# Input norm and attention in one block, with eight row buffers, the first head pair projected beside the gate scalars, and the first delta-rule weights loaded in the last pair

## The diff under test

The norm and the attention become one block. There are nine row buffers (eight of 128 rows and one of meta rows), laid into regions of one arena that attention uses later, so all rows are loaded without waiting for a store. One over the deviation is made with ScalarE's Sqrt and VectorE's reciprocal. The first attention weights are loaded between the rows, the first two pieces of pair 0 stand between the transposes, and the other six after the gate projection, with the gate chain's transposes between them. The bias tiles of pair 0 are filled during the norm. VectorE still does the gate tables and then the masks of pair 0's bias before the first scores. The delta rule's first two weight matrices go to a buffer of their own and are loaded while attention finishes. The functions moved from the old attention block are otherwise as they were.

```diff
+    keep["w_head"] = keep["gdn_scalars"].enter_context(nc.sbuf_tensor("w_head", [P, 2, DC, P], F32))
+    w_head = keep["w_head"]
...
+        X_AT = (F_VT2 + 17 * P + D, F_S, F_S + D, F_S + 2 * D, F_S + 3 * D, F_BIAS + 4 * BIAS_W, F_BIAS + 4 * BIAS_W + D,
+                F_BIAS + 4 * BIAS_W + 2 * D, F_VT2 + 17 * P)
+        x = [flat(at, D) for at in X_AT]
+        wg = flat(F_PTM, DC * P).rearrange("p (c n) -> p c n", c=DC)
...
+            def weights(p):
+                if p == 1:
+                    sp.wait_ge(g_dve, 11)
+                if p >= 2:
+                    sp.wait_ge(proj, NP * (p - 1))
...
+            def load(u):
+                sp.dma_start(x[u], io["x"][P * (u - 1):P * u, :]).then_inc(x_in[u], 16)
+            def store(u):
+                sp.wait_ge(normed_x, u + 1)
+                sp.dma_start(io["xn"][P * (u - 1):P * u, :], x[u]).then_inc(xn_out, 16)
...
+            load(2)
             sp.dma_start(con[:, :], io["const"]).then_inc(const_in, 16)
             sp.dma_start(colv[:, :], io["cols"]).then_inc(const_in, 16)
-            load(0, 2)
-            load(0, 3)
+            for u in (3, 4, 5, 6):
+                load(u)
+            weights(0)
+            load(7)
+            load(8)
             sp.dma_start(wg[:, :, :], io["w_gates"]).then_inc(gate_in, 16)
...
-            with sp.Fori(0, TT // B - 1) as i:
-                for k in range(0, B, 2):
-                    store(i, k)
-                    store(i, k + 1)
-                    for n in (k, k + 1):
-                        meet(sp, xn_out[n], 16 * i + 16, met)
-                        meet(sp, turned, 2 * (B * i + n) + 4, met)
-                        load(i + 1, n)
-            for k in range(B):
-                store(TT // B - 1, k)
-            flat = io["rows"].rearrange("q s h d k t -> (q s h d k t)")
...
+            for u in range(1, STEPS):
+                store(u)
+            bias_load(sp, 0, 0)
...
+            sp.wait_ge(g_act, 7)
+            weights(1)
             for d in range(2):
...
+            bias_load(sp, 1, 0)
+            for p in range(NPAIR):
+                if p + 2 < NPAIR:
+                    weights(p + 2)
+                    bias_load(sp, p + 2, 0)
+                if p == NPAIR - 1:
+                    for m in range(2):
+                        sp.dma_start(w_head[:, m, :, :], io["w_gdn"][0, :, m, :, :]).then_inc(w_head_in, 16)
+                out(p)
+            for k in range(2):
+                sp.wait_ge(ona_out[k], 16 * NPAIR // 2)
             sp.wait_ge(rows_out, 16 * 6)
-            for k in range(B):
-                sp.wait_ge(xn_out[k], 16 * (TT // B))
+            sp.wait_ge(xn_out, 16 * TT)
+            sp.wait_ge(w_head_in, 32)
...
+        @block.gpsimd
+        def _(g):
+            def clear_bias(k):
+                g.memset(bias[:, k, :, :].rearrange("p c n -> p (c n)"), -BIG).then_inc(bias_zero[k], 1)
+                g.wait_ge(bias_zero[k], 1)
+                for kind in (0, 1, 3):
+                    ins = g.memset(bias[:, k, :, BIAS_AT[kind]:BIAS_AT[kind] + META], 0.0)
+                ins.then_inc(bias_zero[k], 1)
+            clear_bias(0)
+            g.memset(qb[:, :, :, :].rearrange("p k b q -> p (k b q)"), 0.0).then_inc(q_zero, 1)
+            bias_load(g, 0, 1)
+            g.wait_ge(xn_out, 16 * TT)
+            g.wait_ge(turned_x, 2 * STEPS)
+            clear_bias(1)
+            for p in range(1, NPAIR):
+                bias_load(g, p, 1)
...
+            def piece(p, i, half):
+                m, a, n = PIECES[i]
+                e = NP * p + i
+                if p == 0 and i < 2:
+                    pe.wait_ge(h_dve, 4 * (4, 6)[i])
+                    pe.wait_ge(h_act, 4 * (4, 6)[i])
+                if half == 0:
+                    if i == 0:
...
+            pe.wait_ge(const_in, 32)
+            for u in range(STEPS):
+                unit(u)
+                if u in (4, 5):
+                    piece(0, 0, u - 4)
+                if u in (6, 7):
+                    piece(0, 1, u - 6)
+            gates()
+            for i in range(2, NP):
+                piece(0, i, 0)
+                piece(0, i, 1)
+                if i >= 3:
+                    turn_v(0, i - 3)
+                if i in (4, 5):
+                    turn_rows(i - 4)
+                if i == 6:
+                    turn_rows(2)
+            ends_of()
+            pe.wait_ge(g_dve, 14)
+            for n in range(NB + LAG + 2):
+                if n < NB:
+                    score(n)
+                if LAG <= n < NB + LAG:
+                    turn_p(n - LAG)
+                if n >= LAG + 4 and (n - LAG) % 4 == 0:
+                    values((n - LAG) // 4 - 1)
+                p, t = n // N_BLK + 1, n % N_BLK
+                if p < NPAIR:
...
+            def scale_of(u, num):
+                n = P if u else META
+                act.wait_ge(stat, 3 * (u + num))
+                act.activation(mv[0:n, u:u + num, 2:3], mv[0:n, u:u + num, 1:2], ACT.Sqrt, bias=C("eps")[0:n, 0:1]).then_inc(std_d, num)
...
+            act.wait_ge(const_in, 32)
+            scale_of(0, 1)
+            scale_of(1, 2)
+            spread(0)
+            for u in range(1, STEPS, 2):
+                if u + 2 < STEPS:
+                    scale_of(u + 2, 2)
+                spread(u)
+                spread(u + 1)
+                if u in (5, 7):
+                    piece(0, (u - 5) // 2)
+            act.activation(nega, V("alog"), ACT.Exp).then_inc(g_act, 1)
+            act.wait_ge(g_dve, 4)
+            act.activation(mag, mag, ACT.Exp, scale=-1.0).then_inc(g_act, 1)
+            act.wait_ge(g_act, 2)
+            act.activation(mag, mag, ACT.Ln, bias=1.0).then_inc(g_act, 1)
+            piece(0, 2)
+            act.wait_ge(g_dve, 7)
+            act.wait_ge(zeroed, 2)
+            for p in (64, 96):
+                act.activation(rows[p:p + 32, p - 64:p - 64 + META], soft[p:p + 32, 0:META], ACT.Exp).then_inc(g_act, 1)
+                act.activation(rows[p:p + 32, P:GW], soft[p:p + 32, META:L], ACT.Exp).then_inc(g_act, 1)
+            for i in range(3, NP):
...
+            def inverse_x(u, num):
+                n = P if u else META
+                v.wait_ge(std_d, u + num)
+                v.reciprocal(mv[0:n, u:u + num, 3:4], mv[0:n, u:u + num, 2:3]).then_inc(inv_x, num)
...
-                        for n in (k + 2, k + 3):
-                            stats_of(B * i + n + 1, n % B, P, i + 1 + n // B)
-                    for n in (k, k + 1):
-                        norm(B * i + n + 1, n, P, 2 * (B * i + k) + 6)
-                    for n in (k, k + 1):
-                        spread(B * i + n + 1, P)
-            stats_of(0, B, META, 1)
-            stats_of(1, 0, P, 1)
-            stats_of(2, 1, P, 1)
-            norm(0, B, META, 2)
+            stats_of(0)
+            stats_of(1)
+            stats_of(2)
+            inverse_x(0, 1)
+            norm_x(0, 1)
             v.wait_ge(const_in, 32)
-            spread(0, META)
-            with v.Fori(0, TT // B - 1) as i:
-                pairs(i, True)
-            pairs(TT // B - 1, False)
+            spread(0)
+            for u in range(1, STEPS, 2):
+                if u + 2 < STEPS:
+                    stats_of(u + 2)
+                    stats_of(u + 3)
+                inverse_x(u, 2)
+                norm_x(u, u + 2)
+                norm_x(u + 1, u + 2)
+                spread(u)
+                spread(u + 1)
...
+def neighbourhood(nc, io, keep):
+    pass
...
-        w = sb("w_head", [P, 2, DC, P])
+        w = keep["w_head"]
...
                          flat[GH * 2 * SEQ:GH * 2 * SEQ + TT * P].unsqueeze(0).to_broadcast([64, TT * P])).then_inc(short_in, 16)
-            weights(*order[0])
-            weights(*order[1])
             sent = 2
...
                     use(n)
-                    if k == 0:
-                        pe.wait_ge(w_in[ld % 2], 16 * (ld // 2) + 16)
+                    if k == 0 and ld >= 2:
+                        pe.wait_ge(w_in[ld % 2], 16 * (ld // 2))
```

More of the change, by code:

```diff
@@ L159, in makers @@
     return sb, ps, sem
+N_BLK = 16
+STRIP = (0, 8, 24, GRID_W - 32)
+KEY_ROW = (0, 0, 4, 8)
+KEY_ROWS = (8, 12, 12, 8)
+WINDOW = 32
+SPAN = META + 12 * WINDOW
+BIAS_AT = (0, META + 8 * WINDOW, META + 8 * WINDOW, 2 * META + 20 * WINDOW)
+BIAS_W = 3 * META + 28 * WINDOW
+LAG = 3
+F_W, F_QB, F_KT, F_VT, F_VTM, F_VT2, F_BIAS = 0, 6144, 10240, 12320, 14368, 14384, 18736
+F_S, F_PT, F_PTM, F_ON, F_ROWS, F_COLR, F_SMALL = 26288, 27888, 30960, 31984, 34032, 35184, 36336
+FRONT = 36900
 def input_norm(nc, io, keep):
@@ L180, in input_norm @@
         GW = STEPS * P
[L182 to L203, removed]
@@ new lines, in input_norm @@
+        vTm = flat(F_VTM, META)
+        vt = flat(F_VT2, 2 * (1 + N_BLK) * P).rearrange("p (k j c) -> p k j c", k=2, c=P)
+        bias = flat(F_BIAS, 8 * BIAS_W).rearrange("p (k c n) -> p k c n", k=2, c=4)
+        s_ = flat(F_S, 4 * SPAN).rearrange("p (k n) -> p k n", k=4)
```

(150 more changed lines are left out.)

266 lines of the change are left out of this document (46 added, 220 removed).

## The program it belongs to

```python
h = layer_norm(concatenate([meta, x]), ln0_g, ln0_b)           # 1040 x 1024
(na_q, na_k, na_v, g_q, g_k, g_v, g_z,
 a_f, a_b, b_f, b_b, gate_na, gate_gdn) = split(h @ w_in, offsets)
# attention: each row attends to 16 meta keys and an 8 x 16 window of the 16 x 64 grid
s = concatenate([q @ k_meta.T, where(col_mask, q @ k_win.T + bias, -inf)]) * scale_of_qk
o_na = softmax(s) @ v
# delta rule, forward and backward: its scalars are
g    = -exp(a_log) * softplus(a + dt_bias)                     # then summed within chunks
beta = sigmoid(b)
o_gdn = gated_deltanet(g_q, g_k, g_v, g_z, g, beta, ...)
x = layer_norm(alpha * h + token_mixer(h), ln1_g, ln1_b)
x = layer_norm(alpha * x + hierarchical_moe(x), ln2_g, ln2_b)
```

## The kernel as it stood

| what | value |
|---|---|
| median of three runs | 2564.54 us (2564.3 to 2568.77) |
| the profiled execution | 2572.74 us, span 2571.0 us |
| TensorE busy in the span | 2289.4 us (89%) |
| norm block: last copy into hT ends | 52.91 us |
| norm block: last VectorE instruction ends | 100.15 us |
| attention block: first transfer issued | 101.01 us |
| attention block: last copy of its output ends | 426.56 us |
| delta block: first transfer issued | 430.26 us |
| granted TensorE clock, 60 to 70 us and 110 to 120 us | 1.00 and 0.94 |
| granted TensorE clock, 80 to 110 us and 430 to 440 us | 0.50 |

### Its profile

The page is one execution under the profiler, slowest core; times in us unless marked ns, Lnnn a source line. Parts: engine busy times, 40 slices in busy tenths (PEclk is TensorE's granted clock), DMA queues, the critical chain, the costliest instruction groups (busy, mean ns, idle before and its releaser), DMA issues. The chain is left out here.

```text
span 2571.0 us, 26451 instructions
## 1 busy us (share of the span) xinstructions
PE 2289.4 (89%) x9088; PEld 1406.7 (55%) x9088; DVE 1144.2 (45%) x2201; ACT 703.5 (27%) x1774; POOL 762.6 (30%) x812
## 2 busy tenths in 40 slices
PE   4599997888999999999997756999999979999987
PEld 3366665566666666666666632444444444444443
DVE  5334443568776777676766520002111342111116
ACT  4133332343444444444444320000000001111110
POOL 0443300044544555445455410002020311231110
PEclk9799998999999999999998977999999979999999
DMA  4242101101010101010101015222122527998845
GB/s 187 46 79 58 34 1 54 41 21 42 26 50 25 50 26 50 25 50 25 50 26 31 21 54 215 84 74 74 46 77 90 208 76 284 336 331 305 320 170 200
DMA packets 100825, 254.47 MB, mean 99 GB/s; under 512 B 42800, under 2 KB 62576, under 8 KB 87120
## 3 DMA queue, kind: packets, MB, share of 16 engines
q1 hardware_dynamic: 84160, 232.71, 26.0%
q0 software_dynamic: 16528, 20.00, 2.6%
HBM read 234.72 MB, written 36.80 MB: 106 GB/s over the span
## 5 line engine op out<-in xcount | busy, mean ns | idle before, releaser
L956 PE MATMUL gdn_bank<-hT,gdn_w_head 128*128 128x347 f32 (+2 forms) x1408 | 494.3, 497 | 14.5 <-DMA gdn_w_head<-in_w_gdn 10.8
L956 PEld LDWEIGHTS gdn_bank<-hT,gdn_w_head 128*128 128x128 f32 x1408 | 266.6, 198 | 171.3 <-issue 63.7
L2221 PE MATMUL tail_bank<-tail_arena 128*128 128x512 f32 x544 | 243.3, 601 | 2.2 <-DVE tail_arena L1957 1.2
L1529 POOL TENSOR_TENSOR gdn_inverse_T_side<-gdn_inverse_T,con 128x512 f32<-128x512 f32 x96 | 158.8, 1657 | 253.4 <-DVE gdn_inverse_T L1415 195.5
L2071 PE MATMUL tail_bank<-hT,tail_arena 128*128 128x512 f32 x512 | 223.9, 595 | 0.0
L1520 POOL TENSOR_TENSOR gdn_M_level_T<-gdn_M_T,con 128x512 f32<-128x512 f32 x112 | 159.8, 1428 | 135.0 <-DVE gdn_M_T L1384 106.6
L567 PE MATMUL na_bank<-hT,na_w_qkv 128*128 128x347 f32 (+5 forms) x512 | 177.4, 493 | 13.9 <-DMA na_w_qkv<-in_w_na 13.9
L2221 PEld LDWEIGHTS tail_bank<-tail_arena 128*128 128x128 f32 x544 | 102.2, 193 | 119.6 <-issue 119.6
L2071 PEld LDWEIGHTS tail_bank<-hT,tail_arena 128*128 128x128 f32 x512 | 97.6, 191 | 120.9 <-issue 120.9
L1814 DVE SCALAR_TENSOR_TENSOR tail_arena<-tail_arena,tail_bank 128x512 f32<-128x512 f32 x32 | 20.6, 684 | 298.6 <-PE tail_bank L2089 298.6
L1028 PE MATMUL gdn_bank<-gdn_inverse_side,gdn_M_level_T 128*128 128x128 f32 x768 | 101.1, 283 | 38.2 <-issue 21.3
(11 more groups left out here) (348 smaller groups left out, 3789.7 us busy)
## 6 DMA issues: line engine op xcount, KB each, us to landing
tail_arena<-in_w_gate_up SPq DMA_DIRECT2D x34, 2048.0 KB, 8.6
tail_arena<-in_w_down SPq DMA_DIRECT2D x34, 1024.0 KB, 11.7
gdn_w_head<-in_w_gdn SPq DMA_DIRECT2D x32, 512.0 KB, 4.0
tail_arena<-in_w_merge SPq DMA_DIRECT2D x16, 1024.0 KB, 5.1
tail_arena<-in_w_merge SPq DMA_DIRECT2D x16, 768.0 KB, 4.3
gdn_decay_rows<-s_rows SPq DMA_DIRECT2D x8, 1024.0 KB, 5.2
gdn_decay_tiles<-s_rows SPq DMA_DIRECT2D x128, 64.0 KB, 3.4
tail_arena<-s_y SPq DMA_DIRECT2D x8, 1024.0 KB, 11.7
```

The costliest lines, as they stand in the source:

```text
L956: ins = pe.matmul(abank(n)[:, 0:hi - lo], w[:, ld % 2, c, :], hT[:, c, lo:hi], start=(c == 0), stop=(c == DC - 1))
L1529: g.tensor_tensor(et[:, bs, :], ft[:, h % 2, bs, :], four(side(k)), ALU.mult).then_inc(et_d, 1)
L2221: ins = pe.matmul(bank[2 + b % 2][:, :], xT[:, b % 2, c, :], w_up[b % RING][:, c, :], start=(c == 0), stop=(c == DC - 1))
```

## A guess before measuring

Between hT's last row and attention's first score, chains were taken to bound the kernel, not TensorE's work. 34 us at the first score plus 6 us in the delta block gave 40 us, so 2524 us, range 2513 to 2537 us.

## Timing with the edit

Faster: a run takes 1.7% less time than it did.

The changed kernel takes 2522.93 us (median of four runs, 2518.36 to 2527.07) against 2566.65 us: 43.7 us less, a ratio of 0.9827 with a 95% interval of 0.9803 to 0.9852. Both kernels run 9088 matmuls, and TensorE is busy for 2280.3 us against 2289.4 us. So 9.1 of the 47.6 us are shorter busy time for the same work, and the rest is idle time that went. In the kernel before, TensorE was busy for 4.4 us between 72 and 107 us.

What follows compares the result with a forecast made beforehand.

Steps and rivals of the forecast that it cites:

- hT complete at about 53 us as before: Norm's transposes: hT finished at about 53 us; unhindered loads and missing Ln/Exp table switches are spent on two pieces, about 9 us.
- Gate projection 19.2 us: After hT, the gate projection takes its 19.2 us, to 72 us.
- Six pieces 36 us, plus 5 us for the gate chain's transposes: After the gate projection: 45.4 less 9 us, about 36 us, plus 5 us for the gate chain's transposes and sums.
- The first score: Start of attention: scores may begin near 113.5 us, before the loss to VectorE's tables and masks is counted.
- Tables and masks cost some 5 us of stall: At the first scores: VectorE has 6.4 us of tables and 4.65 us of masks, TensorE about 6 us of work.
- 34 us were predicted: Front of attention: the first score in effect moves from 153 to about 119 us, 34 us earlier.
- First delta projection 6 us sooner: Start of the delta block: first projection need not wait for its weights, 436.43 becomes about 430.5 us, 6 us more.
- All later work is only shifted: Behind the changed places: all later work is shifted in time, not changed.
- sum of 40 us: Whole kernel: the predicted gains sum to 40 us, so about 2524 us.
- The strongest way to the other side: Bias transfers slow rows and masks, new engine order holds TensorE back over 10 us per pair: about 2575 us; slower 0.03.

Runs made afterwards that it cites:

- run 9088: Not a label of a run: the text says that both kernels, before and changed, run 9088 matmuls.

## Afterwards

### Why the prediction was right in its total, and where its steps missed

The main cause of the 43.7 us is that TensorE's projection of the first head pair (45.4 us) no longer stands behind the gate chain but beside it. At the fourth score of attention, where both kernels do the same work, the changed kernel is 42.5 us ahead (119.22 us against 161.71 us). With all eight pieces put back behind the chain it was 25.4 us later there (144.66 us) and took 2543.05 us instead of 2522.93 us. So 25.4 of the 42.5 us are overlap: six pieces over the chain of softplus, scans and transposes (15.3 us when they alone were put back), two pieces between the transposes of the rows (11.7 us when they alone were put back). The other 17.0 us come from the rest of the change together. hT was complete 4.8 us earlier. From the end of the gate projection to the first score it took 13.4 us less, where before the tables, a barrier and the first weights stood ahead of the pieces (13.9 us from TensorE's last sum of the chain to the first piece, against nothing in that kernel). The gate projection itself was 1.2 us longer there. Which part of the change brought hT's 4.8 us was not tested by itself. By the traces the changed kernel was 1.2 us ahead at the transposes of the first tile of 128 rows, and VectorE, which before waited 3.2 us for rows, waited for none; whether Sqrt in place of Exp and Ln has a share in it stays open.

In the total, the overlap shows with less precision: the medians differ by 20.1 us (2543.05 us against 2522.93 us) and the spans by 17.8 us, as the unchanged blocks behind attention took 6.3 us less in the trace of the kernel with the eight pieces put back.

The prediction's steps, one by one:

- **hT complete at about 53 us as before: missed.** It was complete at 48.1 us. The prediction let two pieces (9 us of TensorE work) eat up what unhindered loads would win. They ate nothing: with these pieces moved away, hT was complete at 48.8 us, and in the kernel with all eight behind the chain at 48.1 us. TensorE waited up to 4.7 us for VectorE between the transposes when no pieces stood there, and a tile's transposes took 1.04 to 1.10 us right behind a half piece, where they took 2.0 us after idling.
- **Gate projection 19.2 us: 1.6 us too long.** It took 17.6 us.
- **Six pieces 36 us, plus 5 us for the gate chain's transposes: 3.7 us too long.** From the gate projection's end to the first score it took 37.3 us. The 9 us subtracted for the two moved pieces were counted at full clock, but before, these two ran until the copy of the second at 118.51 us, 10.8 us, behind a stretch in which the granted clock was 0.50; so six pieces are 34.6 us. The transposes and sums put between the pieces added 2.7 us with their waits, not 5 us.
- **The first score thus came at 103.0 us, not 113.5 us.**
- **Tables and masks cost some 5 us of stall: right for the wait, and the clock behind it was left out.** TensorE waited 5.2 us, and the stretch behind the wait had a granted clock of 0.66. With the masks moved into a gap of VectorE the wait was 0.4 us and the clock 1.00, and the way from the first to the fourth score was 9.4 us instead of 16.2 us: 6.8 us. The net of these steps was 42.5 us where 34 us were predicted.
- **First delta projection 6 us sooner: right.** It follows the last attention store by 3.97 us instead of 9.84 us; with the weights loaded late again it was 9.47 us. In the total it does not show: with the weights loaded late the median of five runs was 2520.52 us, 2.4 us less than the changed kernel's.
- **All later work is only shifted: right within what can be seen.** The changed kernel was 49.9 us ahead at the first delta projection, 47.6 us in the whole span, and 43.7 us in the medians. From the fourth score to the last attention store it took 263.4 us against 264.9 us before (261.7 to 266.3 us over the eight kernels traced). The delta block took 1085.8 us against 1085.5 us, and between 1077.2 and 1089.5 us over these kernels. The blocks behind it took 1043.7 us against 1041.3 us, close to the two ends of what all eight show (1043.8 and 1041.3 us); that is the 2.3 us between 49.9 and 47.6 us.

So the sum of 40 us was 3.7 us below the measured 43.7 us, and 2524 us lay beside 2522.93 us, but that closeness is partly luck: by the traces the front gave 8.5 us more than predicted at the fourth score, and the medians show less than the traces. The interval of the ratio, 38 to 51 us, holds both the 40 us and the 47.6 us of the traces.

The strongest way to the other side was that the small bias transfers would slow the rows, and that the new order of VectorE and ScalarE would hold TensorE back in every pair by over 10 us. The pairs took no longer (263.4 us against 264.9 us, as above). The transfers do load the queues, but no engine waited for a row, because all rows were requested ahead. That is where the eight buffers earn their place: with the last four rows requested only after a store, as four buffers would force it, hT was complete 16.1 us later and the kernel took 2541.68 us. That kernel still asked for the first attention weights ahead of the late rows; four buffers with the weights behind the rows were not tried. In the kernel before, the same rule cost little: VectorE waited 1.1 us and less per load.

### What to carry to other kernels

When a long chain of small steps on other engines leaves TensorE idle, look for independent matmuls to put between its steps, and price them by TensorE's idle time there, not by their own length; work put beside a chain can even cost nothing. When loads are moved forward into a stage that already loads and stores, a load in it that still depends on a store can become dearer: 2.8 us from store to load became 9.6 us here while the moved loads were under way, and it was 2.6 us again at the next pair of rows. So have buffers enough for the rows that fall into that time. Compare traces at the first instruction behind the change that is the same in both, since 12 us of wander in an unchanged stage hide a term of 6 us in the total.

### What the runs showed of the hardware

- The transposes of one row tile (eight records) took 1.97 to 2.02 us where TensorE had idled in front of them, and 1.04 to 1.10 us behind a half piece of projection. The granted clock reads 1.00 in both stretches, so the profile's clock column does not name the cause; the durations do show the difference.
- The gate projection, the same matmuls each time, took 20.5 us in the two kernels that left out the pieces between the transposes and 15.9 to 19.3 us in the five that have them; in the kernel before, without such pieces, it took 19.3 us. With the first two pieces moved behind the projection, TensorE had 3, 4 and 4 of its matmuls in the three stretches of 2 us from 53 us on, and 6 to 7 in each of the next five, all at a granted clock of 1.00; in the changed kernel the slow matmuls lie between 50 and 54 us, and there the column does read 0.55 and 0.60. That pieces ahead of the projection shorten it fits these runs, but the spread among equal kernels (15.9 to 19.3 us) is as large as the effect, so it is not shown.
- Idle time cost twice. After a wait of 5.2 us the next half piece took 3.69 us instead of 2.32 us, with a granted clock of 0.66 over 10 us; where the wait was 0.4 us the same half piece took 2.32 us at 1.00. The Trainium skill describes in "TensorE: Matmul & The Clock Gate", section "HAM oscillation — how this bites in real kernels", that waits between bursts of matmuls send the array back to its slower level (1.2 instead of 2.4 GHz); the trace agrees for this wait, by the 0.66 beside the 1.00.
- The issue of the first two row stores and that of the loads that wait for them were 2.8 us apart in the kernel before, where the weights and masks had landed. They were 9.6 us apart where 3328 KB of weights and masks had been requested ahead of them and 48 transfers of 16 KB ran beside them, and 2.6 us apart at the next two rows.
